# Two layers of attention and experts on one core: expert rows summed by TensorE, layer 1's transposes placed sooner, two more weight units of each further expert tile split, gate vectors loaded later

## Chip, cores, metric

One core of a Trainium2 chip runs the whole program. The metric is the device time of one execution in microseconds, as a median of several runs. The engines are TensorE (PE in the profile; PEld is its weight loading), VectorE (DVE), ScalarE (ACT), GpSimd (POOL) and SyncE (SP, which here only starts DMAs).

## What is computed

One inference step of two layers over 640 rows of 1024 columns: 128 prompt rows and 512 latent rows. Per layer:

```python
sh1, sc1, gt1, sh2, sc2, gt2 = modulation(cond, w_mod, b_mod)
h = rms_norm(x, g_norm1) * (1 + sc1) + sh1
... = split_projection(h @ w_in)          # q, k, v of two attentions, two gates
x = x + gt1 * (mixed @ w_out)
h2 = rms_norm(x, g_norm2) * (1 + sc2) + sh2
x = x + gt2 * moe(h2)                     # 16 experts, 2 per row, weighted

hid = silu(h @ w_gate[e]) * (h @ w_up[e])   # per expert, 1024 -> 256
out = out + combine[..., e:e+1] * (hid @ w_down[e])
```

All of it is fp32. Each row has two experts, so it has two result rows whose sum is the output of `moe`; `gt2` is the "gate vector" that multiplies this sum.

## The kernel before

**Matmuls.** A product that must be exact to fp32 is made in one of two ways: as a plain fp32 matmul, or as `pass3` (L1786 to L1790), three passes over values split in two parts, hi·hi, lo·hi and hi·lo. Weights come from memory in units of 128x1024 values (512 KB), started by SyncE. ScalarE makes the high part of a unit (a copy, L814), VectorE the low part (unit minus high part, L1162). TensorE then takes one unit as two blocks, six passes.

**The experts.** The rows of an expert are gathered in tiles of 128. There are 25 tiles a layer: one *base* tile for each of the 16 experts and nine *further* tiles (`over` in the code), for experts with more rows, in the fixed order base, further, base, base, further, ..., base, further. A tile has four units of gate and up weights (k = 0 to 3) and two of down weights (k = 4, 5). For a base tile all are split. For a further tile, whose expert is known only at run time, only the down units are (ScalarE L1069, VectorE L1547); gate and up are eight plain fp32 matmuls (L2115). TensorE's loop over the tiles n is written out as: gate and up of n, transposes of the gathered rows of n+1 (L2092), down of n−1, transposes of `hid` of n (L2143). ScalarE's is: high parts of the next base tile's units 0 to 3, silu of n (L1113), copies of the rows of n+1 (L1093), unit 4, eviction of half of down n−1 (`ysb`, L1104), high part of the transposed `hid` (L1121), unit 5. VectorE follows the same order: low parts, `hid` = silu times up (L1674), low parts of the rows (L1633, base tiles only), the other half of the eviction (L1645), low part of `hid` (L1688). Each engine runs its instructions in order.

**Loads and stores.** SyncE starts the base weights two base tiles ahead, and the six units of the next further tile (L604 to L608) behind the weights that wait for the gate/up of the first base tile after the last further one. GpSimd gathers rows and stores the weighted result rows of each tile (L781), one tile behind. After the last tile SyncE loads the rows back, two for each of the five token tiles t = 0 (prompt) to 4 (`Y1[t]`, `Y2[t]`, L568).

**Behind a layer's experts.** VectorE adds the two rows of t = 0 (L1286), GpSimd those of t = 1 to 4 (L795). VectorE multiplies by the gate vector (`gt`, L1292) and adds to x (L1296). In the last layer SyncE then writes x out. In layer 0 the head of layer 1 follows: ScalarE squares (L877), takes the root (L881) and writes normalized rows (L885), TensorE transposes these (L1714), ScalarE and VectorE evict and split them (L891 to L897, L1272), and TensorE projects tile by tile with the four units of the first chunk of `w_in`. `head_unit` (L1869) says ahead of which unit k of tile t the transposes of tile t+1 stand: k = 1 in layer 0 (behind one unit), k = 3 in layer 1 (behind three). ScalarE's evictions of tile t−1 (L910, L911) stand ahead of the normalized rows of tile t+1. The second pair of gate vectors is loaded by GpSimd in the middle of a layer, ahead of the experts (L752 to L759).

## Time and profile before

| what | value |
|---|---|
| median of 3 runs | 1765.75 us (1765.42 to 1767.76) |
| the profiled execution | 1770.82 us, its span 1769.0 us |
| TensorE's granted clock, mean | 0.958 |
| busy: TensorE / VectorE / ScalarE / GpSimd | 1621.6 / 1091.1 / 858.3 / 228.9 us |
| experts of layer 0 | about 617 to 877 us |
| rows back, sums, head of layer 1 | about 877 to 945 us |
| experts of layer 1 | about 1481 to 1737 us |
| tail | 1737 to 1769 us |

The share of an engine's busy time says how near it is to be the bound on average. Where an engine is idle, the square bracket behind a timeline row says for how long and what ended it.

### The profile page before, as it was taken

What the parts mean: (1) busy time and instruction counts of PE and PEld (TensorE: products, weight loads), DVE (VectorE), ACT (ScalarE), POOL (GpSimd) and SP (SyncE); (2) the same over time, 40 slices, a digit from 0 to 9 for tenths busy, and PEclk for the clock granted to TensorE, in tenths of its full rate; (3) what the DMA queues carried; (4) which work ended last, traced back from release to release, by engine and by line L of the source; (5) the groups of instructions that cost most, each with busy time, mean ns of one, the idle gap of its engine ahead of it and who ended that gap; (6) DMA issues with size and microseconds to landing.
All of it is one profiled execution on the core that took longest, in us unless ns stands there. A gap on an engine that the chain in (4) does not pass through costs nothing.

```text
span 1769.0 us, 22472 instructions
## 1 busy us (share of the span) xinstructions
PE 1621.6 (92%) x8352; PEld 1227.1 (69%) x8352; DVE 1091.1 (62%) x1909; ACT 858.3 (49%) x1537; POOL 228.9 (13%) x265
## 2 busy tenths in 40 slices
PE   3999999999999799999669999999999995999992
PEld 0777777777887577777447677777778883777771
DVE  2476656346465678787676556444556566878765
ACT  4544553355423257676554445344552233767660
POOL 1000000011100112222120000001110001222212
PEclk9999999999999799999879999999999996999996
DMA  9531225434646689999635411453435545999974
GB/s 343 194 127 53 72 98 165 149 115 148 227 140 253 241 336 356 378 354 372 219 123 196 167 37 60 152 200 106 153 118 195 203 158 186 336 377 354 383 288 188
DMA packets 106779, 368.00 MB, mean 208 GB/s; under 512 B 20384, under 2 KB 20448, under 8 KB 106160
## 3 DMA queue, kind: packets, MB, share of 16 engines
q1 hardware_dynamic: 76752, 279.48, 43.3%
q0 software_dynamic: 29776, 84.48, 13.5%
q10 hardware_dynamic: 144, 2.62, 0.4%
q8 instruction: 67, 1.10, 0.3%
q14 instruction: 40, 0.33, 0.1%
HBM read 347.03 MB, written 49.45 MB: 224 GB/s over the span
## 4 chain that ended last, share of the span: by engine, by line
PE 88%; DVE 5%; DMA 3%; ACT 2%; SPq 1%; issue 1%; POOL 0%; POOLq 0%; DVEq 0%; ACTq 0%
PE ps L1788 21%; PE ps L1790 20%; PE ps L1789 20%; PE ps L2115 7%; PE ps L1780 5%; PE ps L2092 3%; PE ps L1937 2%; PE ps L1919 2%; PE ps L1752 2%; PE ps L1997 2%; PE ps L1971 1%; PE ps L2045 1%; SPq L532 1%; DMA raw_p<-w_stream 1%; DMA xg<-h_d,inv_i 1%
## 5 line engine op out<-in xcount | busy, mean ns | idle before, releaser
L1162 DVE TENSOR_TENSOR lo<-raw,hi 128x1024 fp32r<-128x1024 f32 x298 | 352.7, 1220 | 100.1 <-ACT hi L814 99.9
L1788 PE MATMUL ps<-hi,hT_hi 128*128 128x512 f32 x960 | 395.5, 412 | 20.0 <-DVE hT_lo L1272 17.0
L1790 PE MATMUL ps<-hi,hT_lo 128*128 128x512 f32 x960 | 379.0, 395 | 0.0
L1789 PE MATMUL ps<-lo,hT_hi 128*128 128x512 f32 x960 | 377.8, 394 | 0.0
L814 ACT ACTIVATE hi<-raw 128x1024 fp32r<-128x1024 f32 x298 | 299.2, 1055 | 135.2 <-DMA raw<-w_stream 135.2
L1788 PEld LDWEIGHTS ps<-hi,hT_hi 128*128 128x128 f32 x960 | 182.5, 190 | 79.5 <-issue 25.0
L1790 PEld LDWEIGHTS ps<-hi,hT_lo 128*128 128x128 f32 x960 | 182.5, 190 | 41.0
L1789 PEld LDWEIGHTS ps<-lo,hT_hi 128*128 128x128 f32 x960 | 183.4, 191 | 33.4
L2115 PE MATMUL ps<-over,xT 128*128 128x512 f32 x288 | 126.6, 592 | 0.0
L1788 PE MATMUL ps<-hi,xT_hi 128*128 128x512 f32 x256 | 105.2, 411 | 3.0 <-DVE xT_lo L1633 3.0
L781 POOL DMA_INDIRECT ye_d<-ysb,row_i x50 | 56.7, 1134 | 370.8 <-DVE ysb L1645 330.2
L1789 PE MATMUL ps<-lo,xT_hi 128*128 128x512 f32 x256 | 101.8, 398 | 0.0
L1790 PE MATMUL ps<-hi,xT_lo 128*128 128x512 f32 x256 | 101.6, 397 | 0.0
L2115 PEld LDWEIGHTS ps<-over,xT 128*128 128x128 f32 x288 | 53.3, 190 | 60.3 <-issue 60.3
L994 ACT ACTIVATE e_da<-ps,neg_m 128x640 f32<-128x640 f32 (+1 forms) x80 | 55.9, 705 | 73.1 <-DVE neg_m L1424 73.0
L1424 DVE TENSOR_REDUCE neg_m<-ps 128x1 f32<-128x640 f32 (+1 forms) x80 | 53.7, 713 | 58.3 <-PE ps L1926 38.3
L1113 ACT ACTIVATE silu_g<-ps 128x256 f32<-128x256 f32 x50 | 19.2, 384 | 115.2 <-PE ps L1790 79.8
L1277 DVE TENSOR_REDUCE ssum<-sq 128x8 f32<-128x512 f32 x40 | 27.4, 686 | 75.0 <-ACT stg L911 75.0
L910 ACT ACTIVATE sq<-ps 128x512 f32<-128x512 f32 x40 | 23.9, 596 | 101.1 <-PE ps L1790 101.1
L850 ACT ACTIVATE pT_na<-ps 128x384 f32<-128x384 f32 (+1 forms) x80 | 31.8, 447 | 75.8 <-PE ps L1780 75.8
L766 POOL DMA_INDIRECT xg<-h_d,inv_i x50 | 57.2, 1144 | 78.9 <-issue 32.4
L2092 PEld LDWEIGHTS ps<-ident,xg 128*128 128x128 f32 x400 | 47.3, 142 | 24.3 <-DMA xg<-h_d,inv_i 11.8
(289 smaller groups left out, 2814.8 us busy)
## 6 DMA issues: line engine op xcount, KB each, us to landing
raw<-w_moe SPq DMA_DIRECT2D x192, 512.0 KB, 7.0
raw<-w_stream SPq DMA_DIRECT2D x112, 512.0 KB, 4.2
over<-w_moe SPq DMA_DIRECT2D x108, 512.0 KB, 8.1
raw_m<-w_stream SPq DMA_DIRECT2D x70, 512.0 KB, 5.5
bias_na<-na_bias POOLq DMA_DIRECT2D x32, 384.0 KB, 3.3
sg<-sg_d POOLq DMA_DIRECT2D x8, 1280.0 KB, 9.3
y<-ye_d SPq DMA_DIRECT2D x20, 512.0 KB, 8.1
raw_p<-w_stream SPq DMA_DIRECT2D x16, 512.0 KB, 16.0
```

The source lines that it names most:

```text
L766: po.indirect_dma_start(xg[n % 2][:], None, h2_d, bass.IndirectOffsetOnAxis(inv_i[:, XD_COL[n]:XD_COL[n] + 1], 0), bounds_check=NT * P - 1 ...
L781: po.indirect_dma_start(ye_d, bass.IndirectOffsetOnAxis(row_i[:, XD_COL[n]:XD_COL[n] + 1], 0), ysb[n % 2][:], None, bounds_check=2 * NT * ...
L814: act.activation(hi[s][:], raw[s][:], ACT.Copy).then_inc(is_hi.sem, 1)
L994: act.activation(e_da[:, i % 2, m, 0:nk], ps_flat[:, m * 1024:m * 1024 + nk], ACT.Exp, bias=neg_m[:, 2 * (i % 2) + m:2 * (i % 2) + m + 1], ...
L1162: dve.tensor_tensor(lo[s][:], raw[s][:], hi[s][:].bitcast(F32), ALU.subtract).then_inc(is_lo.sem, 1)
L1424: dve.tensor_reduce(neg_m[:, c:c + 1], ps_flat[:, m * 1024:m * 1024 + nk], AX.X, ALU.max, negate=True).then_inc(mx_done.sem, 1)
L1780: ins = pe.transpose(ps[:, 5 + n % 2, j * P:(j + 1) * P], src, ident[:])
L1788: pe.matmul(out, w_hi, m_hi, start=first, stop=False)
L1789: pe.matmul(out, w_hi, m_lo, start=False, stop=False)
L1790: return pe.matmul(out, w_lo, m_hi, start=False, stop=last)
L2092: ins = pe.transpose(ps[:, 5 + j, q * P:(q + 1) * P], xg[n % 2][:, c * P:(c + 1) * P], ident[:])
L2115: ins = pe.matmul(ps[:, 0, :], xT[:, kc, :], over[k][:, j * 512:(j + 1) * 512], start=(kc == 0), stop=(kc == KC - 1))
```

## The change

It has four parts. (1) Units 2 and 3 of each further tile are split as well: kc 0 to 3 of its gate/up stay plain fp32, kc 4 to 7 become `pass3`, with the second half of the rows split too. (2) The second pair of gate vectors is loaded later, on GpSimd's queue between the last but one and the last store of rows, behind a wait for the last further tile's gate/up; the buffers of the two new high parts lie over these vectors. (3) GpSimd's sums are gone. TensorE makes them for t = 1, 2 behind layer 0 and for t = 1 to 4 behind layer 1 (`sum_rows`, four plain fp32 matmuls with the identity a tile, into PSUM, from which the multiplication by the gate vector reads); VectorE makes the others. (4) In layer 1 the transposes of tile t+1 stand ahead of k = 1, as in layer 0.

```diff
+        over_hi = [at(f"over_hi{2 + i}", [P, 2 * 512], F32R, kb) for i, kb in enumerate((20, 24))] + over_hi
...
+        SUMMED = [(1, 2), (1, 2, 3, 4)]
+        def sum_bank(t):
+            return 0 if t in (3, 4) and t % 2 else 2
...
-                        po.wait_ge(xu_done.sem, xu_done.at(l, NT - 1))
-                        for cond in range(2):
-                            load_vec(gt[:, cond, :], 5, cond, gate_loaded)
...
+                po.wait_ge(o_used.sem, o_used.at(l, (N_OVER - 1) * MU + 3))
+                for cond in range(2):
+                    load_vec(gt[:, cond, :], 5, cond, gate_loaded)
                 store_rows(MOE_TILES - 1)
-                for t in range(1, NT):
-                    po.wait_ge(gathered[t].sem, gathered[t].at(l, 1))
-                    po.tensor_tensor(Y1[t][:], Y1[t][:], Y2[t][:], ALU.add).then_inc(y_sum.sem, 1)
...
-                        dst = xT_hi if IS_BASE[n] else xT
+                        dst = xT_hi if IS_BASE[n] or j == 1 else xT
...
-                    if after is not None and IS_BASE[after]:
-                        for k in range(4):
+                    if after is not None:
+                        for k in range(0 if IS_BASE[after] else 2, 4):
                             moe_hi(after, k)
                     act.wait_ge(*unit_used(l, n, 3))
                     act.activation(silu_g[:], ps[:, 0, 0:D_EXP], ACT.Silu).then_inc(silu_done.sem, 1)
...
+                    if t in SUMMED[l]:
                         dve.wait_ge(y_sum.sem, y_sum.at(l, t - 1))
+                        b = sum_bank(t)
+                        return chained(dve.tensor_tensor(Y1[t][:], ps_flat[:, b * 512:(b + 2) * 512], gt[:, GI(t), :],
+                                                         ALU.mult))
...
-                    if nxt is not None and IS_BASE[nxt]:
-                        for k in range(4):
+                    if nxt is not None:
+                        for k in range(0 if IS_BASE[nxt] else 2, 4):
                             moe_lo(nxt, k)
...
+            def sum_rows(l, t):
+                if t == 1:
+                    pe.wait_ge(y_act.sem, y_act.at(l, MOE_TILES - 1))
+                    pe.wait_ge(y_dve.sem, y_dve.at(l, MOE_TILES - 1))
+                else:
+                    pe.wait_ge(x_ready.sem, x_ready.at(l, t - 2 if t in (3, 4) else t - 1))
+                pe.wait_ge(gathered[t].sem, gathered[t].at(l, 1))
+                for j in range(2):
+                    cs = slice(j * 512, (j + 1) * 512)
+                    pe.matmul(ps[:, sum_bank(t) + j, :], ident[:], Y1[t][:, cs], start=True, stop=False)
+                    ins = pe.matmul(ps[:, sum_bank(t) + j, :], ident[:], Y2[t][:, cs], start=False, stop=True)
+                ins.then_inc(y_sum.sem, 1)
...
-                    if k == (1 if l == 0 else KQ["w_in"] - 1) and t + 1 < NT:
+                    if k == 1 and t + 1 < NT:
                         head_rows_in(l, t + 1)
...
+                            sum_rows(l - 1, 1)
                             head_rows_in(l, 0)
+                            sum_rows(l - 1, 2)
...
-                            pe.wait_ge(o_loaded[k].sem, o_loaded[k].at(l, SCHED[n][1]))
+                            if k < 2:
+                                pe.wait_ge(o_loaded[k].sem, o_loaded[k].at(l, SCHED[n][1]))
+                            else:
+                                pe.wait_ge(is_lo.sem, is_lo.at(l, msplit(n, k)))
+                            if k == 2:
+                                pe.wait_ge(xt_lo.sem, xt_lo.at(l, XT_LO[n]))
                             for j in range(2):
                                 kc = 2 * k + j
-                                ins = pe.matmul(ps[:, 0, :], xT[:, kc, :], over[k][:, j * 512:(j + 1) * 512],
-                                                start=(kc == 0), stop=(kc == KC - 1))
+                                cs = slice(j * 512, (j + 1) * 512)
+                                if k < 2:
+                                    ins = pe.matmul(ps[:, 0, :], xT[:, kc, :], over[k][:, cs], start=(kc == 0), stop=False)
+                                else:
+                                    ins = pass3(ps[:, 0, :], xT_hi[:, kc, :], xT_lo[:, kc, :], over_hi[k - 2][:, cs],
+                                                over_lo[k - 2][:, cs], False, kc == KC - 1)
...
+            for t in SUMMED[DEPTH - 1]:
+                sum_rows(DEPTH - 1, t)
```

What it moves is seen in the order of instructions on each engine. First ScalarE in the expert loop, at a base tile whose next tile is a further one (`silu_g` is this base tile's; the first `hi` rows are its own down units, `xT` the next tile's rows). Before:

```order
L814 ACTIVATE hi_233<-raw_231 128x1024 [waits w_loaded10]
L1104 ACTIVATE ysb_248<-ps,w_slot 128x512 [waits o_used]
L1121 ACTIVATE hidT_hi<-ps 128x256 [waits ht_done]
L814 ACTIVATE hi_236<-raw_234 128x1024 [waits w_loaded11]
L1113 ACTIVATE silu_g<-ps 128x256 [waits w_used3]
L1093 ACTIVATE xT<-ps 128x512 [waits xt_done] x2
L814 ACTIVATE hi_63<-raw_61 128x1024 [waits w_loaded4]
```

and after:

```order
L818 ACTIVATE hi_236<-raw_234 128x1024 [waits w_loaded11]
L1073 ACTIVATE over_hi_247<-over_239 128x1024 [waits o_loaded2]
L1073 ACTIVATE over_hi_248<-over_240 128x1024 [waits o_loaded3]
L1117 ACTIVATE silu_g<-ps 128x256 [waits w_used3]
L1097 ACTIVATE xT<-ps 128x512 [waits xt_done]
L1097 ACTIVATE xT_hi<-ps 128x512 [waits xt_done]
L818 ACTIVATE hi_63<-raw_61 128x1024 [waits w_loaded4]
```

Two copies that wait for the further tile's units 2 and 3 stand ahead of silu; VectorE has their two subtractions ahead of `hid` in the same way. SyncE's order is the same in both.

Then TensorE at the start of layer 1 (`y_0` and `y_1` are rows of token tiles 0 and 1, `hi_51` to `hi_60` units of `w_in`). Before:

```order
L1714 MATMUL ps<-ident,y_0_146 128x128 [waits xn_ready]
L1714 MATMUL ps<-ident,y_0_146 128x128 x7
L1788 MATMUL ps<-hi_51,hT_hi 128x512 [waits w_lo,h_lo]
...
L1788 MATMUL ps<-hi_57,hT_hi 128x512
L1789 MATMUL ps<-lo_56,hT_hi 128x512
L1790 MATMUL ps<-hi_57,hT_lo 128x512
L1714 MATMUL ps<-ident,y_1_147 128x128 [waits hf_dve,hf_act,xn_ready]
L1714 MATMUL ps<-ident,y_1_147 128x128 x7
L1788 MATMUL ps<-hi_60,hT_hi 128x512 [waits w_lo]
```

and after:

```order
L1745 MATMUL ps<-y_1_147,ident 128x512 [waits gathered1,y_dve,y_act]
L1746 MATMUL ps<-y_1_152,ident 128x512
...
L1720 MATMUL ps<-ident,y_0_146 128x128 [waits xn_ready]
L1720 MATMUL ps<-ident,y_0_146 128x128 x7
L1745 MATMUL ps<-y_2_148,ident 128x512 [waits gathered2,x_ready]
L1746 MATMUL ps<-y_2_153,ident 128x512
...
L1807 MATMUL ps<-hi_51,hT_hi 128x512 [waits w_lo,h_lo]
...
L1720 MATMUL ps<-ident,y_1_147 128x128 [waits hf_dve,hf_act,xn_ready]
L1720 MATMUL ps<-ident,y_1_147 128x128 x7
L1807 MATMUL ps<-hi_54,hT_hi 128x512 [waits w_lo]
```

The sums of tiles 1 and 2 stand on either side of the first transposes, and the transposes of the second tile stand behind one unit (`hi_51`) instead of three.

## Rows read from the trace of the kernel before

**Rows 1.** The page, chain that ended last: shares of the span by engine.

```profile
PE 88%; DVE 5%; DMA 3%; ACT 2%; SPq 1%; issue 1%; POOL 0%; POOLq 0%; DVEq 0%; ACTq 0%
```

**Rows 2.** Stretches: us, busy (count) PE, PEld, DVE, ACT, POOL; clock, DMA share, GB/s.

```profile
617.00:877.00 260.00, 251.40 (x1122) 184.49 (x1122) 193.81 (x241) 170.15 (x241) 53.70 (x48) 0.98 0.88 336
908.90:918.90 10.00, 8.23 (x32) 6.43 (x32) 6.47 (x14) 6.00 (x13) 0.00 (x0) 0.83 0.00 0
928.90:937.40 8.50, 6.74 (x32) 5.18 (x32) 4.11 (x12) 6.04 (x14) 1.33 (x2) 1.00 0.39 152
1737.00:1769.00 32.00, 0.00 (x0) 0.00 (x0) 19.50 (x11) 0.00 (x0) 12.23 (x5) 0.53 0.64 246
```

**Rows 3.** Timeline of PE, layer 0's experts: start us, us, engine, line, operation.

```profile
642.09 0.40 PE L1789 MATMUL ps<-lo,xT_hi 128*128 128x512 f32 x1
647.08 0.39 PE L1790 MATMUL ps<-hi,xT_lo 128*128 128x512 f32 x1
660.65 7.03 PE L2115 MATMUL ps<-over,xT 128*128 128x512 f32 x16
667.52 1.04 PE L2092 MATMUL ps<-ident,xg 128*128 128x128 f32 x8
```

**Rows 4.** Unit 3's load (issued 650.4, 1543.3, 1690.5; last: us to landing); hid's transposes.

```profile
over<-w_moe SPq DMA_DIRECT2D x1, 512.0 KB, 8.6
over<-w_moe SPq DMA_DIRECT2D x1, 512.0 KB, 7.9
over<-w_moe SPq DMA_DIRECT2D x1, 512.0 KB, 9.3
660.44 0.38 PE L2143 MATMUL ps<-ident,hid 128*128 128x128 f32 x2
1553.49 0.38 PE L2143 MATMUL ps<-ident,hid 128*128 128x128 f32 x2
1700.56 0.38 PE L2143 MATMUL ps<-ident,hid 128*128 128x128 f32 x2
```

**Rows 5.** Groups: count | busy us, mean ns | idle before it, releaser.

```profile
L1547 DVE TENSOR_TENSOR over_lo<-over,over_hi 128x1024 fp32r<-128x1024 f32 x36 | 44.1, 1226 | 12.8 <-ACT over_hi L1069 10.4
L1069 ACT ACTIVATE over_hi<-over 128x1024 fp32r<-128x1024 f32 x36 | 38.2, 1061 | 0.0
L1674 DVE TENSOR_TENSOR hid<-ps,silu_g 128x256 f32<-128x256 f32 x50 | 21.0, 420 | 63.8 <-ACT silu_g L1113 63.8
```

**Rows 6.** Timeline of ACT at that base tile; in brackets the idle time before.

```profile
657.00 0.38 ACT L1113 ACTIVATE silu_g<-ps 128x256 f32<-128x256 f32 x1 [3.96 <-PE ps L1790]
```

**Rows 7.** Timeline of PE and ACT at layer 1's first chunk.

```profile
898.65 0.80 PE L1788 MATMUL ps<-hi,hT_hi 128*128 128x512 f32 x1 [4.63 <-DVE hT_lo L1272]
908.90 0.50 PE L1788 MATMUL ps<-hi,hT_hi 128*128 128x512 f32 x1 [1.76 <-DVE hT_lo L1272]
928.92 0.50 PE L1788 MATMUL ps<-hi,hT_hi 128*128 128x512 f32 x1 [1.76 <-DVE hT_lo L1272]
931.96 1.15 ACT L885 ACTIVATE y<-x,nr 128x1024 f32<-128x1024 f32 x1 [1.46 <-DVE nr L1253]
933.16 1.09 PE L1714 MATMUL ps<-ident,y 128*128 128x128 f32 x8
937.41 0.50 PE L1788 MATMUL ps<-hi,hT_hi 128*128 128x512 f32 x1 [1.75 <-DVE hT_lo L1272]
```

**Rows 8.** Timeline of the tail.

```profile
1747.35 11.51 POOL L795 TENSOR_TENSOR y<-y,y 128x1024 f32<-128x1024 f32 x4 [9.23 <-DMA y<-ye_d]
1750.04 3.35 DVE L1292 TENSOR_TENSOR y<-y,gt 128x1024 f32<-128x1024 f32 x1 [2.23 <-POOL y L795]
1763.51 1.22 DVE L1292 TENSOR_TENSOR y<-y,gt 128x1024 f32<-128x1024 f32 x1
1764.77 1.23 DVE L1296 TENSOR_TENSOR x<-x,y 128x1024 f32<-128x1024 f32 x1
```

**Rows 9.** Timeline of POOL: the last store of rows, layer 0.

```profile
875.09 0.97 POOL L781 DMA_INDIRECT ye_d<-ysb,row_i  x1 [5.51 <-DVE ysb L1645]
```

More of the change, by code:

```diff
@@ L69 @@
 N_OVER_BEFORE = [n - N_BASE_BEFORE[n] for n in range(MOE_TILES)]
+XT_LO = [2 * b + o for b, o in zip(N_BASE_BEFORE, N_OVER_BEFORE)]
 XD_COL = [n if kind == "base" else N_EXP + n for kind, n in SCHED]
@@ L75 @@
 for _n in range(MOE_TILES):
-    if _n + 1 < MOE_TILES and IS_BASE[_n + 1]:
-        SPLITS += [("e", _n + 1, k) for k in range(4)]
+    if _n + 1 < MOE_TILES:
+        SPLITS += [("e", _n + 1, k) for k in range(0 if IS_BASE[_n + 1] else 2, 4)]
     if _n >= 1:
@@ L315, in program @@
         over = [at(f"over{s}", [P, 2 * 512], F32, kb) for s, kb in enumerate(over_kb)]
-        over_lo = [at(f"over_lo{s}", [P, 2 * 512], F32R, kb) for s, kb in enumerate(over_kb[4:])]
+        over_lo = [at(f"over_lo{s}", [P, 2 * 512], F32R, kb) for s, kb in enumerate(over_kb[2:])]
+        over_hi = [at(f"over_hi{2 + i}", [P, 2 * 512], F32R, kb) for i, kb in enumerate((20, 24))] + over_hi
         xg = [in_lo("xg0", [P, D], F32, 8), at("xg1", [P, D], F32, 56)]
@@ L445, in program @@
         inv_ready = Signal("inv_ready", 1)
-        y_sum = Signal("y_sum", NT - 1)
         etab_ready = Signal("etab_ready", 1)
@@ L452, in program @@
         xt_act = Signal("xt_act", 2 * MOE_TILES)
-        xt_lo = Signal("xt_lo", 2 * N_EXP)
+        xt_lo = Signal("xt_lo", 2 * N_EXP + N_OVER)
         silu_done = Signal("silu_done", MOE_TILES)
@@ L463, in program @@
         x_ready = Signal("x_ready", NT)
+        y_sum = Signal("y_sum", 2)
         def mslot(n, s):
@@ L1068, in moe_hi @@
                         act.wait_ge(o_loaded[k].sem, o_loaded[k].at(l, SCHED[n][1]))
-                        act.activation(over_hi[k - 4][:], over[k][:], ACT.Copy).then_inc(is_hi.sem, 1)
+                        act.activation(over_hi[k - 2][:], over[k][:], ACT.Copy).then_inc(is_hi.sem, 1)
                         return
@@ L1281, in mix_rows, with gate_rows @@
                 def mix_rows(l, t):
-                    if t >= 1:
+                    dve.wait_ge(gathered[t].sem, gathered[t].at(l, 1))
+                    after(chained(dve.tensor_tensor(Y1[t][:], Y1[t][:], Y2[t][:], ALU.add)))
+                def gate_rows(l, t):
+                    if t in SUMMED[l]:
                         dve.wait_ge(y_sum.sem, y_sum.at(l, t - 1))
-                        return
-                    dve.wait_ge(gathered[0].sem, gathered[0].at(l, 1))
-                    after(chained(dve.tensor_tensor(Y1[0][:], Y1[0][:], Y2[0][:], ALU.add)))
-                def gate_rows(l, t):
+                        b = sum_bank(t)
+                        return chained(dve.tensor_tensor(Y1[t][:], ps_flat[:, b * 512:(b + 2) * 512], gt[:, GI(t), :],
+                                                         ALU.mult))
                     mix_rows(l, t)
@@ L1546, in moe_lo @@
                         dve.wait_ge(is_hi.sem, is_hi.at(l, msplit(n, k)))
-                        dve.tensor_tensor(over_lo[k - 4][:], over[k][:], over_hi[k - 4][:].bitcast(F32),
+                        dve.tensor_tensor(over_lo[k - 2][:], over[k][:], over_hi[k - 2][:].bitcast(F32),
                                           ALU.subtract).then_inc(is_lo.sem, 1)
@@ L1630, in x_lo @@
                 def x_lo(n):
-                    for j in range(2):
+                    for j in range(0 if IS_BASE[n] else 1, 2):
                         dve.wait_ge(xt_act.sem, xt_act.at(l, 2 * n + j))
@@ L1674, in _ @@
                     dve.tensor_tensor(hid[:], ps[:, 0, D_EXP:2 * D_EXP], silu_g[:], ALU.mult).then_inc(hid_done.sem, 1)
-                    if nxt is not None and IS_BASE[nxt]:
+                    if nxt is not None:
                         x_lo(nxt)
@@ L2096, in gate_up @@
                     if IS_BASE[n]:
-                        pe.wait_ge(xt_lo.sem, xt_lo.at(l, 2 * N_BASE_BEFORE[n] + 1))
+                        pe.wait_ge(xt_lo.sem, xt_lo.at(l, XT_LO[n] + 1))
                     else:
@@ L2135, in down @@
                                 ins = pass3(ps[:, 2 + c, :], hidT_hi[:, k, :], hidT_lo[:, k, :],
-                                            over_hi[k][:, c * 512:(c + 1) * 512], over_lo[k][:, c * 512:(c + 1) * 512],
+                                            over_hi[2 + k][:, c * 512:(c + 1) * 512], over_lo[2 + k][:, c * 512:(c + 1) * 512],
                                             k == 0, k == 1)
```

## The prediction

> **What bounds the kernel now.** I read the chain of waits first, because it says whose work sets the end. [rows 1] gives TensorE 88% of it, VectorE 5% and the DMAs 3%: time taken from TensorE counts, unless TensorE is made to wait instead. The busy table by stretch comes next [rows 2]. Its first line is the expert stage of layer 0, 260 us: TensorE works 251.4 of them at a granted clock of 0.98, VectorE 193.8, ScalarE 170.2, and the DMA engines are 88% busy. So an operation more on VectorE or ScalarE has room there, but anything that waits for a load has not. The next two lines are two of the five token tiles with which layer 1 begins (clock 0.83 in one, 1.00 in the other), the last is the tail, 32 us in which TensorE does nothing. The change touches all three places. The sum is made on the profiled execution (span 1769.0 us, its own time 1770.82) and added to the median 1765.75, which is 5.07 lower; the edits are differences, so I carry them over unscaled.
>
> **A, TensorE in the further tiles.** A gate/up of a further tile is 8 matmuls in plain fp32 today. From its start to that of the transposes behind it are 667.52 − 660.65 = 6.87 us [rows 3], 0.859 us each. A split matmul is three passes, and 22 of them follow one another in 647.08 − 642.09 = 4.99 us, 0.227 each, so 0.681 us. Four of the eight change over: 4 × (0.859 − 0.681) = 0.71 us a tile, × 18 tiles = **−12.8 us**, all on the engine that sets the end.
>
> **B, the new waits for the two split units.** Units 2 and 3 of the next further tile are now copied by ScalarE ahead of silu of the base tile before it, and subtracted by VectorE ahead of hid of that tile. Both engines go in order, so silu, hid and everything behind them (the gathered rows' copies, the evictions of down) stand behind the landing of unit 3. SyncE's order is as before. In the first such tile unit 3 is issued at 650.4 and needs 8.6 us, so it lands at 659.0; TensorE transposes hid at 660.44 [rows 4]. Behind the landing come the copy of unit 3 (1.06 us), its subtraction (1.23; silu runs beside it) and hid (0.42) [rows 5]: 2.7 us, so hid is there at 661.7, and TensorE waits 1.27. Today it doesn't wait there: silu ran at 657.00, on a ScalarE that had been idle for 3.96 us [rows 6]. The same sum for the others (landing + 2.7 − start of the transposes) gives 0.42 in the best (1543.3 + 7.9 + 2.7 − 1553.49) and 1.94 in the last (1690.5 + 9.3 + 2.7 − 1700.56). There are fourteen of them, seven a layer, with a sum of 21.0 us; the first further tile of a layer is loaded long ahead and the last one's predecessor has time to spare, so these add nothing. A later TensorE does not help: SyncE issues these loads behind weights that wait for the gate/up of the base tile two before, so they move along with TensorE. Bounds: 14 × 0.42 = 6 at the least row, 14 × 1.94 = 27 at the greatest. I take **+21.0**.
>
> **C, VectorE's and ScalarE's added work.** Per further tile two copies (2.1 us) and on VectorE two subtractions (2.5) and one half of the rows' low parts (128x512, half the elements of a subtraction, so an estimate of 0.6 us). By the first line of [rows 2] a layer's nine tiles would bring VectorE from 194 to some 222 of 260 us: hidden, **0**. If the cover failed where TensorE now also waits for the low part of the rows, 0.6 × 18 = +11; against this speaks that TensorE first has four fp32 matmuls (3.4 us) to do.
>
> **D, the head of layer 1.** The transposes of token tile t+1 now stand behind the first of tile t's four weight units, not behind the third. In the tile that starts at 928.92 their rows come from ScalarE at 931.96 + 1.15 = 933.1, 4.2 us after the start, and TensorE had just come to them (933.16) [rows 7]. ScalarE's order is not changed: that copy still stands behind the evictions of the tile before. So TensorE will stop after one unit (6 passes of A, 1.4 us), wait 2.8 us, and then do the transposes (0.8 of their 1.09, the rest lying beside the next matmul) and three units (4.1): 9.1 us, with no wait for the low parts at the end (the next tile starts 937.41 − 933.16 = 4.25 us after its transposes today, so it could at 8.45). Today a tile takes 8.5 us at full clock, with a wait of 1.75 at its end, and 10.0 where the clock fell to its lower level, 1.2 GHz, behind that wait [rows 2, 7]. Four tiles took 937.41 − 898.65 = 38.8 us; after the change it is 4 × 9.1 = 36.4 if the clock stays, and 1.5 more for each tile in which it falls behind the wait, which is longer than today's: 42.4. The start: GpSimd's additions go, beside which VectorE is slower (its gate 3.35 us in place of 1.22, [rows 8]), and that gives back some 2 us; but TensorE does the sum of tile 1 before the first transposes and that of tile 2 before the first unit, each 4 fp32 matmuls, 3.4 us at full clock by [rows 3] and 6.9 at half. I take the start as 1 us sooner and the clock as falling in most of the tiles: **+2**, bounds −4 and +6.
>
> **E, the tail.** Today GpSimd adds the rows of tiles 1 to 4 from 1747.35 on, 11.51 us in all, and VectorE's gate and addition follow; x of the last tile is done at 1764.77 + 1.23 = 1766.0 [rows 8]. After: tile 1's sum on TensorE starts at 1747.3 too, but on an engine that does nothing from before 1737 on, in a stretch of clock 0.53 [rows 2]: 5.0 to 6.9 us, to 1753; gate and addition 2.45, to 1755.5; tile 2 uses the same banks and waits for that, to 1759 to 1762; tile 3 and 4 3.4 each behind it, 1766 to 1769; gate and addition 2.45: 1768.5 to 1771.5. At full clock throughout it would be 1747.3 + 3.4 + 2.45 + 3 × 3.4 + 2.45 = 1765.8, no change; at half clock throughout 1747.3 + 4 × 6.9 + 4.9 = 1779.8. I take **+4**, since the row nearest to it is a tail at 0.53 and the waits between sums are 2.45; bounds 0 and +14.
>
> By the Trainium skill, "SBUF — State Buffer", section "SBUF: two separate sides", VectorE and GpSimd share a pair of ports that is locked for a whole instruction when both read two operands from SBUF. The trace agrees: VectorE's gate took 3.35 us beside GpSimd's additions and 1.22 after them [rows 8]. By that rule alone the tail would end 3 × 2.1 = 6 us sooner and the sum would be 10 us lower than with my +4.
>
> **F, the gate vectors.** Two loads stand on GpSimd's queue ahead of the last store of rows. Each occupies the queue like that store, about 1 us, and the store, at 875.09, came after 5.51 us of waiting [rows 9], so they pass in that wait. They share the DMA engines with the store: **+0.5**, bounds 0 and +4.
>
> **Sum.** −12.8 + 21.0 + 0 + 2 + 4 + 0.5 = **+14.7**, 1765.75 + 14.7 = 1780.5 us.
>
> **Rivals.** First, *the split units land in time*: if unit 3 came 2 us sooner, the waits of B would vanish. It decides at a landing 2.7 us before the transposes of hid. For it speaks that the best of the fourteen is only 0.42 short; against it that the engines are 88% busy and all fourteen are short. It gives −12.8 + 2 + 4 + 0.5 = −6.3, 1759.5 us, faster than before. Chance 0.13. Second, *TensorE's clock falls behind the new waits*: in the head a wait of 1.76 us was followed by a lower clock in the tile at 908.90 and by none in that at 928.92, at a price of 10.0 − 8.5 = 1.5 us [rows 2, 7]; six of the fourteen waits of B are 1.75 or longer. That is 6 × 1.5 = +9 on the forecast, 1789.5; with all fourteen 1801.5. Chance 0.16. Third, *the freed VectorE sets the time*: without GpSimd beside it VectorE's three slowed operations shrink by 2.1 us each in the tail, the sums run at full clock behind the landings, and head and start bring their −4. The tail then ends 6 sooner at best: −12.8 + 21 − 4 − 6 + 0.5 = −1, 1764.5; with TensorE's chain of sums as worked out at full clock (0 for the tail) 1770.5. Against it: sum, gate, addition and the next sum follow one another. Chance 0.13, half of it at the upper end. That the change does not do what it says is not open: the order of the instructions shows each part.
>
> **Numbers.** Forecast 0.58, rivals 0.13, 0.16 and 0.13. A difference of 0.2%, 3.5 us, is about what a measurement of this kernel can tell from no change. Faster: the first rival and a little of the third, 0.14. Same: most of the lower half of the third, 0.07. Slower: the rest, 0.79. The range leaves out half of the first rival, below 1759, and the part of the second above 1793: **1759 to 1793**.
>
> **What the profile after would show.** A further gate/up of 6.2 us in place of 6.87 (A); waits of TensorE at the transposes of hid ahead of a further tile, 0.4 to 1.9 us, with hid as what ended them (B); a gap of some 2.8 us behind the first unit of each of layer 1's first tiles, ended by ScalarE's normalized rows, and none at the tile's end (D); the last addition to x at 1770 on the old scale (E). The forecast is wrong if the transposes of hid are not waited for, or if the clock's rows fall well below 0.98 in the expert stages.

## The result, and the profile after

The changed kernel takes 1790.39 us (median; 1782.79 to 1795.47), the kernel before 1765.98 in the same comparison: a ratio of 1.0123, with a 95% interval of 1.0101 to 1.0144. It is slower by 24.4 us. The profiled execution of the changed kernel took 1786.27 us, its span is 1784.5: 15.5 us longer than that of before.

Where these 15.5 us lie, by TensorE's start times in both traces:

| stretch | before, us | after, us | difference |
|---|---|---|---|
| experts of layer 0 (first gate/up pass to last down pass) | 251.3 | 260.1 | +8.8 |
| from there to the first unit of layer 1 | 27.15 | 24.5 | −2.6 |
| from there to the experts of layer 1 | 586.25 | 584.5 | −1.8 |
| experts of layer 1 | 250.2 | 257.2 | +7.0 |
| last down pass to the end | 33.9 | 38.05 | +4.15 |

The same stretches in the table by window (columns as in [rows 2]): the two expert stages, two tiles of the head, and the tail.

```profile
620.00:880.50 260.50, 246.15 (x1150) 189.33 (x1150) 211.76 (x263) 180.64 (x251) 69.88 (x49) 0.99 0.89 333
1489.00:1746.80 257.80, 244.69 (x1146) 188.82 (x1146) 209.09 (x258) 177.11 (x248) 72.40 (x49) 0.99 0.84 314
904.70:913.60 8.90, 8.57 (x40) 6.39 (x38) 6.08 (x15) 6.35 (x13) 0.00 (x0) 1.00 0.01 2
924.20:934.80 10.60, 8.18 (x33) 6.46 (x32) 7.59 (x16) 6.25 (x12) 0.56 (x1) 0.84 0.44 185
1747.00:1784.50 37.50, 15.86 (x32) 6.55 (x32) 14.10 (x12) 0.56 (x1) 1.02 (x1) 0.81 0.62 237
```

TensorE's clock is 0.99 in both expert stages: in the changed kernel it fell there behind one wait (shown below). In the head it is 1.00 in one tile and 0.84 in another, as in [rows 2].

**A further tile** (timeline of TensorE; compare [rows 3] and the first start in [rows 4]):

```profile
691.14 0.44 PE L2173 MATMUL ps<-ident,hid 128*128 128x128 f32 x2 [1.67 <-DVE hid L1680]
691.42 3.60 PE L2143 MATMUL ps<-over,xT 128*128 128x512 f32 x8
694.45 0.80 PE L1807 MATMUL ps<-over_hi,xT_hi 128*128 128x512 f32 x1
697.61 1.03 PE L2113 MATMUL ps<-ident,xg 128*128 128x128 f32 x8
```

From 691.42 to 697.61 are 6.19 us in place of 6.87: 0.68 saved, and the same in 15 of the 18 tiles (the last tile of each layer, behind which no transposes stand, saves 0.7 together with the passes behind it; the third exception follows below). But ahead of it TensorE was idle for 1.67 us, and what ended that is hid. The chain behind this wait, first the load of unit 3 (issued at 679.8, us to landing last), then ScalarE, then VectorE:

```profile
over<-w_moe SPq DMA_DIRECT2D x1, 512.0 KB, 8.6
```

```profile
687.15 1.06 ACT L1073 ACTIVATE over_hi<-over 128x1024 fp32r<-128x1024 f32 x1 [5.13 <-DMA over<-w_moe]
688.43 1.07 ACT L1073 ACTIVATE over_hi<-over 128x1024 fp32r<-128x1024 f32 x1 [0.21 <-DMA over<-w_moe]
689.40 0.36 ACT L1117 ACTIVATE silu_g<-ps 128x256 f32<-128x256 f32 x1
```

```profile
688.25 2.51 DVE L1553 TENSOR_TENSOR over_lo<-over,over_hi 128x1024 fp32r<-128x1024 f32 x2 [4.95 <-ACT over_hi L1073]
690.67 0.42 DVE L1680 TENSOR_TENSOR hid<-ps,silu_g 128x256 f32<-128x256 f32 x1
```

Unit 3 lands at 688.4; ScalarE had been idle for 5.13 us waiting for unit 2 and then again for unit 3, and only behind the two copies comes silu, at 689.40 (the row that answers to [rows 6], where silu ran as soon as TensorE was done). VectorE's two subtractions end at 690.7, hid at 691.1. All waits of this kind in the profile (us in total, times, longest):

```profile
PE ps L2173 <- DVE hid L1680: 24.4, 15, 2.3
```

Behind one of these waits, 1.89 us long, TensorE's clock fell to its lower level, 1.2 GHz, for a stretch. The further tile behind it (the start of its fp32 matmuls, then its window with the columns of [rows 2]):

```profile
753.00 5.29 PE L2143 MATMUL ps<-over,xT 128*128 128x512 f32 x8
753.00:760.87 7.87, 7.87 (x22) 4.33 (x21) 7.83 (x9) 5.85 (x8) 3.45 (x2) 0.78 0.96 383
```

It took 7.87 us in place of 6.19, at a clock of 0.78: 1.7 us lost. TensorE waited for nothing inside it. The waits of 2.33 and 2.26 us were not followed by a fall.

**Head and tail.** TensorE at the start of layer 1: the first transposes and the sum of tile 2; then those of a later tile, which wait for ScalarE's normalized rows.

```profile
898.87 1.04 PE L1720 MATMUL ps<-ident,y 128*128 128x128 f32 x8
901.61 1.13 PE L1745 MATMUL ps<-y,ident 128*128 128x512 f32 x2 [1.70 <-DVE x L1302]
916.03 1.09 PE L1720 MATMUL ps<-ident,y 128*128 128x128 f32 x8 [2.43 <-ACT y L889]
```

In the tail (all engines): the gate vectors, the last store, the first sum and what followed it, the last addition.

```profile
1744.64 1.19 POOL L685 DMA_DIRECT2D gt<-mod_d  x2
1748.48 1.02 POOL L786 DMA_INDIRECT ye_d<-ysb,row_i  x1 [2.64 <-DVE ysb L1651]
1760.49 2.04 PE L1745 MATMUL ps<-y,ident 128*128 128x512 f32 x2 [13.65 <-DMA y<-ye_d]
1765.82 1.22 DVE L1293 TENSOR_TENSOR y<-ps,gt 128x1024 f32<-128x1024 f32 x1 [5.13 <-PE ps L1746]
1768.36 1.13 PE L1745 MATMUL ps<-y,ident 128*128 128x512 f32 x2 [2.58 <-DVE x L1302]
1780.22 1.23 DVE L1302 TENSOR_TENSOR x<-x,y 128x1024 f32<-128x1024 f32 x1
```

### The profile page after: what moved, and what is told of

It reads as the page before. It is cut to its first block and busy times, and to the rows that moved or that the text cites. A ratio compares the mean times of both kernels' runs of the same rounds, so it can differ in the third digit from the quotient of the medians.

```text
span 1784.5 us, 22818 instructions
## 1 busy us (share of the span) xinstructions
PE 1633.0 (92%) x8472; PEld 1247.8 (70%) x8472; DVE 1129.0 (63%) x1965; ACT 892.6 (50%) x1573; POOL 242.0 (14%) x257
## 5 line engine op out<-in xcount | busy, mean ns | idle before, releaser
L1553 DVE TENSOR_TENSOR over_lo<-over,over_hi 128x1024 fp32r<-128x1024 f32 x72 | 87.7, 1224 | 76.8 <-ACT over_hi L1073 73.7
L786 POOL DMA_INDIRECT ye_d<-ysb,row_i x50 | 72.1, 1441 | 350.3 <-DVE ysb L1651 326.8
L1073 ACT ACTIVATE over_hi<-over 128x1024 fp32r<-128x1024 f32 x72 | 75.8, 1060 | 82.4 <-DMA over<-w_moe 82.4
L771 POOL DMA_INDIRECT xg<-h_d,inv_i x50 | 77.0, 1540 | 78.0 <-issue 32.6
L2143 PE MATMUL ps<-over,xT 128*128 128x512 f32 x144 | 66.5, 605 | 0.0
L2113 PE MATMUL ps<-ident,xg 128*128 128x128 f32 x400 | 52.7, 275 | 10.7 <-DMA xg<-h_d,inv_i 10.7
```

The source lines that it names most:

```text
L771: po.indirect_dma_start(xg[n % 2][:], None, h2_d, bass.IndirectOffsetOnAxis(inv_i[:, XD_COL[n]:XD_COL[n] + 1], 0), bounds_check=NT * P - 1 ...
L786: po.indirect_dma_start(ye_d, bass.IndirectOffsetOnAxis(row_i[:, XD_COL[n]:XD_COL[n] + 1], 0), ysb[n % 2][:], None, bounds_check=2 * NT * ...
L1073: act.activation(over_hi[k - 2][:], over[k][:], ACT.Copy).then_inc(is_hi.sem, 1)
L1553: dve.tensor_tensor(over_lo[k - 2][:], over[k][:], over_hi[k - 2][:].bitcast(F32), ALU.subtract).then_inc(is_lo.sem, 1)
L2143: ins = pe.matmul(ps[:, 0, :], xT[:, kc, :], over[k][:, cs], start=(kc == 0), stop=False)
```

## Experiments

Each is compared with runs of the kernel before made beside it; the medians of these lay between 1766 and 1768 us.

**The changed kernel again.**

> The changed kernel once more, nothing left out. It is the baseline of the runs beside it, and shows whether its times scatter (they lay between 1783 and 1795 us) because the waits ahead of the transposes of hid change in length from run to run, or because of the clock. If the waits (theory): those of the 14 base tiles ahead of a further tile sum to 24 to 30 us in the profile, at a granted clock above 0.97 in both expert stages, and a longer time goes with a larger sum. If the clock (rival): the sum stays at 25.6 us and the clock of an expert stage lies below 0.95 in a longer run.

Measured: 1789.72 us (1787.19 to 1794.25), the profiled execution 1790.88. The waits for hid in that profile:

```profile
PE ps L2173 <- DVE hid L1680: 27.4, 14, 2.8
```

27.4 us against 24.4 in an execution 4.6 us shorter; the clock is 0.967 and 0.966. In the second one the clock fell in two further tiles (7.90 us each, behind waits of 1.94 and 2.83 us) and not in one, which is 1.7 us more. 3.0 and 1.7 are together 4.7. So the scatter of this kernel, larger than that of before, goes with the waits and with the clock behind them, as far as two profiles can tell.

**The splits alone, and all but the splits.**

> The kernel before with the split of units 2 and 3 alone and the later load of the gate vectors that it needs; the sums are GpSimd's and the transposes of layer 1 stand ahead of the fourth unit, as before. Theory: expert stages 7 to 9 us longer than before, each, and nothing else but 1.5 us of a slower last store: 1766 + 16 + 1.5 = 1783 us (1778 to 1790). Rival (the loss lies in the sums and the earlier transposes): 1766 - 12 = 1754.

Measured: 1791.27 us, ratio 1.015 (1.0122 to 1.0178). The expert stages are 12.4 and 7.5 us longer than before, the end behind the last down pass 1.65 us. The splits with their late gate vectors make the whole loss by themselves; it is 8 us more than I expected.

> The changed kernel without the split of units 2 and 3 (gate/up of a further tile is again eight plain fp32 matmuls); the sums by TensorE, the earlier transposes and the late gate vectors stay. Theory: expert stages as before; start and head of layer 1 some 2.5 us shorter, tail 4 us longer: 1766 to 1770 us. Rival (the splits bring their 12 us and the rest costs): about 1798.

Measured: 1772.69 us, ratio 1.003 (1.0009 to 1.005). The expert stages are as before (250.05 and 250.6 us), the way to the first unit of layer 1 is 26.1 us (27.15 before), the tail 38.2 (33.9). So sums, transposes and gate vectors together cost some 6 us, most of it in the tail; I had expected 4 at the most. The two parts add up to 31 us, the whole change costs 23 beside the same baseline. The late gate vectors, 1.5 us, are in both parts; the rest is of the size by which the expert stages of the changed kernel differ between its two profiles (517.4 and 523.5 us in sum), and no run settles it.

**The splits behind hid.** The first attempt to take the wait away:

```diff
-                    if after is not None:
-                        for k in range(0 if IS_BASE[after] else 2, 4):
+                    if after is not None and IS_BASE[after]:
+                        for k in range(4):
                             moe_hi(after, k)
                     act.wait_ge(*unit_used(l, n, 3))
                     act.activation(silu_g[:], ps[:, 0, 0:D_EXP], ACT.Silu).then_inc(silu_done.sem, 1)
                     if after is not None:
                         x_in_act(after)
+                    if after is not None and not IS_BASE[after]:
+                        for k in range(2, 4):
+                            moe_hi(after, k)
```

and the same on VectorE, behind `x_lo`.

> One thing is altered against the changed kernel: ScalarE copies units 2 and 3 of the next further tile behind silu and behind the copies of the gathered rows, and VectorE subtracts them behind hid and the low parts of the rows, not ahead of silu and hid. Theory (the cost is that silu and hid stand behind a landing): the waits ahead of hid's transposes go from 25.6 us to under 2, the gate/up of a further tile stays at 6.2 us in place of 6.87, each expert stage becomes some 6 us shorter than in the kernel before, and the time is 1762 us (1757 to 1768). Rival (the wait for the landing only moves into the further tile, which needs the split units 3.0 us after its start): some 1 us of wait remains in each of 14 tiles, 1774 to 1778. Second rival (the loss lies in the tail and the head): the time stays above 1785.

Measured: 1793.67 us, ratio 1.0162 (1.0145 to 1.0178). None of the expectations: the waits for hid are gone and the time is not better. What TensorE waits for in the experts of layer 0 now:

```profile
PE ps L2119 <- DMA xg<-h_d,inv_i: 9.2, 4, 2.9
PE ps L1813 <- DVE xT_lo L1642: 2.9, 5, 0.8
PE ps L2179 <- DVE hid L1683: 0.4, 1, 0.4
```

It waits for gathered rows. GpSimd issues a gather behind a store, and in the case ahead of a wait the store held GpSimd for 6 us (timeline of GpSimd):

```profile
669.30 6.02 POOL L786 DMA_INDIRECT ye_d<-ysb,row_i  x1 [5.57 <-DVE ysb L1654]
675.63 1.02 POOL L771 DMA_INDIRECT xg<-h_d,inv_i  x1 [0.30 <-issue]
```

Eight of the 50 stores took that long; in the kernel before the longest took 1.5 us. I took VectorE's two added subtractions to be what kept GpSimd out, and tested that together with an earlier gather.

**VectorE's added work taken away.** The subtraction of units 2 and 3 covers 2 columns of 1024, and the pass that reads the low part reads the high one.

> The late splits with VectorE's subtraction of a further tile's units 2 and 3 cut from 1024 columns to 2; TensorE's third pass reads the high part in the place of the low one, so the low parts of these units are left out of the result. Transfers and TensorE's passes stay as they are. Theory (the cost is VectorE's subtractions, by keeping GpSimd from issuing): no store above 2 us of GpSimd, TensorE's waits for gathered rows under 2 us a layer, 1760 to 1768 us. Rival (the transfers are the bound): 1788 to 1795, as with the late splits.

Measured: 1793.00 us, ratio 1.0145 (1.012 to 1.017). The theory falls: eight stores still took 6 us (two more took 2.0), and TensorE waits as before, behind the four of them in this layer.

```profile
PE ps L2120 <- DMA xg<-h_d,inv_i: 10.0, 4, 3.0
```

A store and VectorE beside it in this run (GpSimd, then VectorE):

```profile
669.14 6.03 POOL L786 DMA_INDIRECT ye_d<-ysb,row_i  x1 [5.57 <-DVE ysb L1655]
```

```profile
668.20 0.41 DVE L1701 TENSOR_TENSOR hidT_lo<-ps,hidT_hi 128x256 fp32r<-128x256 f32 x1
668.53 1.21 DVE L1557 TENSOR_TENSOR over_lo<-over,over_hi 128x1024 fp32r<-128x1024 f32 x1
669.66 4.62 DVE L1169 TENSOR_TENSOR lo<-raw,hi 128x1024 fp32r<-128x1024 f32 x4
```

and the store at the same place in the kernel before:

```profile
672.97 1.01 POOL L781 DMA_INDIRECT ye_d<-ysb,row_i  x1 [8.29 <-DVE ysb L1645]
```

```profile
672.35 0.42 DVE L1688 TENSOR_TENSOR hidT_lo<-ps,hidT_hi 128x256 fp32r<-128x256 f32 x1 [0.24 <-ACT hidT_hi L1121]
673.30 1.23 DVE L1547 TENSOR_TENSOR over_lo<-over,over_hi 128x1024 fp32r<-128x1024 f32 x1 [0.52 <-ACT over_hi L1069]
```

and a third store, again of the run without the added subtractions:

```profile
762.91 1.48 POOL L786 DMA_INDIRECT ye_d<-ysb,row_i  x1 [5.58 <-DVE ysb L1655]
```

```profile
762.31 1.21 DVE L1557 TENSOR_TENSOR over_lo<-over,over_hi 128x1024 fp32r<-128x1024 f32 x1
763.44 4.62 DVE L1169 TENSOR_TENSOR lo<-raw,hi 128x1024 fp32r<-128x1024 f32 x4
```

The store takes 1.01 us where it begins in a pause of VectorE (672.77 to 673.30, in which VectorE waits for ScalarE), and 6.03 us where it begins 0.6 us into a run of five subtractions (668.53 to 674.3): it ends some 0.9 us behind that run. The third store begins at the same place of the same run, 0.6 us behind 762.31, and takes 1.48 us: it ends 0.9 us behind the first subtraction (763.52). In the three runs with late splits (the one above, this one, and the next) 18 stores took more than 5.8 us; each began in the first subtraction of a run of five that starts with the further tile's unit 5, and ended 0.9 us behind the fifth. The other 58 stores of these runs that began in a run of five ended 0.9 us behind its first subtraction, and so did 25 in the changed kernel (1.71 us at the most). So VectorE's subtractions hold the store, some to the end of one and some to the end of the whole run.

The added subtractions are not the cause: these are the low parts of the further tile's unit 5 and of four base units, which both kernels have. What is new is that stores begin in such a run, as ScalarE and VectorE come about 1 us later against TensorE when two copies more stand ahead of the evictions (the low part of hid begins 2.2 us behind TensorE's transposes here, 668.20 − 665.96, and 1.2 before, 672.35 − 671.16). Neither the missing pause nor the place decides between 1.5 and 6 us, since the changed kernel has no pause there either; what does is open. The Trainium skill describes such a lock ("SBUF — State Buffer", section "SBUF: two separate sides"): GpSimd can't write the descriptors of its DMAs while VectorE runs an operation in a mode that takes the ports which both share. Of `tensor_tensor` with both operands in SBUF, the operation of these subtractions, the section says that it holds a GpSimd instruction which reads SBUF, but that a probe did not see it stall a DMA. Here it held these stores.

**Gathers ahead of stores.** GpSimd starts the gather of tile n+3, not n+2, ahead of the store of tile n−1:

```diff
-                    if n + 2 < MOE_TILES:
-                        rows(n + 2)
+                    if n == 0:
+                        rows(2)
+                    if n + 3 < MOE_TILES:
+                        rows(n + 3)
                     if n >= 1:
                         store_rows(n - 1)
```

On the late splits:

> The late splits (units 2 and 3 split behind silu and hid), and GpSimd starts each gather of rows one step earlier, ahead of the store of result rows that it stood behind. Theory now: with the splits late the landing is no longer waited for, but VectorE's added subtractions stand back to back with its others while GpSimd issues a store, and the store then takes 6 us of GpSimd instead of 1.1 (8 of 50 did in the late splits), so that the gather behind it lands 1.5 to 3 us after TensorE wants it. With the gather ahead of the store those waits go: TensorE's waits for gathered rows under 2 us a layer (9.2 before), time 1768 to 1778 us. Rival (the transfers as a whole are the bound, the DMA engines being 0.9 busy): the waits move to the weights and the time stays at 1788 to 1795.

Measured: 1781.75 us, ratio 1.0081 (1.0057 to 1.0104), 12 us less than without the edit but above the range. The waits for gathered rows are gone; in their place stand others, on VectorE, which is late:

```profile
PE ps L1815 <- DVE xT_lo L1644: 6.6, 8, 1.4
PE ps L2181 <- DVE hid L1685: 1.7, 4, 0.6
```

On the changed kernel:

> The changed kernel (splits ahead of silu and hid) with each gather ahead of the store. Theory: here the waits are for hid behind the landing of unit 3, which an earlier gather doesn't shorten: 1786 to 1794 us, waits for hid of 24 to 30 us as before. Rival (the gathers' lateness was the cause in the changed kernel too): 1770 to 1778.

Measured: 1809.99 us, ratio 1.025 (1.0215 to 1.0284): 20 us slower still. The earlier gathers stand beside the load of the units, and unit 3 lands later: issued at 679.7 it took 9.9 us in place of 8.6, and ScalarE's copy of it began at 689.56, not at 688.43. Every such delay is a wait for hid:

```profile
689.56 1.06 ACT L1075 ACTIVATE over_hi<-over 128x1024 fp32r<-128x1024 f32 x1 [0.23 <-DMA over<-w_moe]
```

```profile
PE ps L2175 <- DVE hid L1682: 18.5, 7, 3.2
```

18.5 us in layer 0 (12.9 in the changed kernel), 35.5 in both layers (24.4). In the mean of the fourteen tiles unit 3 took 9.7 us in place of 8.6. The waits are only half of the loss: the two expert stages are 22.4 us longer than in the changed kernel, 11.1 of it waits, and some 10 TensorE's clock, which fell behind seven of the fourteen waits here (of 2.2 to 3.3 us; the further tiles behind them took 7.8 to 7.9 us in place of 6.2) and behind one in the changed kernel. A run from which I expected no change showed the mechanism best: what stands behind the landing follows the landing.

On the kernel before:

> The kernel before with each gather ahead of the store and nothing else, as the baseline of the two runs with that edit. TensorE waits for no gather within the expert stages of the kernel before, so: no change, 1764 to 1768 us. Rival (an earlier gather takes the place of a weight unit in the queues and TensorE waits for that): 1770 or more.

Measured: 1764.31 us, ratio 0.9983 (0.9969 to 0.9996): at most a small gain. Unit 3 lands later here too, after 10.0 us in place of 8.8 in the mean of the same fourteen tiles, but the expert stages stay as they were (250.1 us each): in this kernel nothing that TensorE needs soon stands behind that landing.

**The units sooner.** The cause taken away instead of the order of the splits: SyncE starts units 0 to 3 of the next further tile ahead of four base units.

```diff
                 for n in range(MOE_TILES):
+                    if n >= 1 and not IS_BASE[n - 1] and N_OVER_BEFORE[n - 1] + 1 < N_OVER:
+                        over_weights(N_OVER_BEFORE[n - 1] + 1, 0, 4)
                     if IS_BASE[n] and N_BASE_BEFORE[n] + 2 < N_EXP:
                         weights(base_at[N_BASE_BEFORE[n] + 2], 0, 4)
...
-                        over_weights(N_OVER_BEFORE[n - 1] + 1)
+                        over_weights(N_OVER_BEFORE[n - 1] + 1, 4, MU)
```

> The changed kernel with one edit in SyncE's order: units 0 to 3 of the next further tile are started ahead of the four base units that they stood behind, so they land some 5 us sooner; units 4 and 5 stay behind them. ScalarE's and VectorE's order is the changed kernel's (splits ahead of silu and hid). Theory (what is lost is a chain that begins at the landing of units 2 and 3: silu and hid behind it, and, where these are freed, ScalarE and VectorE still late by the split and GpSimd's store caught in VectorE's run of subtractions): with the units there in time the waits for hid fall from 25 us to under 4, no store takes more than 2 us of GpSimd, and the expert stages become 5 to 7 us shorter each than before: 1764 to 1772 us. Rival (VectorE and ScalarE have too much to do with the two splits, wherever they stand): waits of TensorE for hid, for the rows' low parts or for gathered rows of 15 us or more remain, 1780 to 1790. Second rival (the base units, now later, are waited for): TensorE waits for low parts of base units.

Measured: 1760.26 us (1757.01 to 1764.84), ratio 0.9953 (0.9935 to 0.9971): 30 us less than the changed kernel, by the order of loads alone, less than the kernel before, and below the range. One store took 2.04 us, the others 1.5 at the most. TensorE's waits in the experts of layer 0, and ScalarE at a base tile whose next tile is a further one:

```profile
PE ps L1809 <- DVE xT_lo L1641: 1.4, 1, 1.4
PE ps L1809 <- DVE hidT_lo L1696: 1.3, 1, 1.3
PE ps L2175 <- DVE hid L1682: 0.6, 1, 0.6
```

```profile
681.99 2.00 ACT L1075 ACTIVATE over_hi<-over 128x1024 fp32r<-128x1024 f32 x2
685.96 0.39 ACT L1119 ACTIVATE silu_g<-ps 128x256 f32<-128x256 f32 x1 [1.97 <-PE ps L1811]
```

The copies of both units are done at 684.0 and ScalarE waits for TensorE at silu again. The expert stages (windows; columns as in [rows 2]) take 245 and 243.8 us, 6 to 7 less than before, at a DMA share of 0.92 and 0.87:

```profile
621.70:866.70 245.00, 242.96 (x1150) 189.15 (x1150) 213.46 (x263) 181.54 (x251) 65.49 (x49) 0.99 0.92 353
1478.50:1722.30 243.80, 242.35 (x1146) 188.71 (x1146) 210.87 (x258) 177.75 (x248) 66.20 (x49) 0.99 0.87 330
```

The transfers were thus not the bound, nor VectorE's and ScalarE's work.

**Towards a better kernel.** With the units sooner, gathers ahead of stores, all sums by VectorE, and the transposes at k = 3 as before:

> The run with earlier units, and beside it: each gather ahead of the store, all sums of expert rows by VectorE, the transposes of layer 1 ahead of the fourth unit as in the kernel before. Theory: the expert stages keep their gain of 5 to 7 us each, the tail is bound by VectorE's 15 operations of 1.23 us, 18.4 us from the first landing, so 3.5 us shorter than before, and the start of layer 1 some 2 us shorter: 1750 to 1758 us. Rival (VectorE is the bound in the expert stages): 1764 or more.

Measured: 1748.80 us (1746.64 to 1750.74), ratio 0.9879 (0.9842 to 0.9916), a little below the range. VectorE's first and last operation of the tail:

```profile
1727.57 1.23 DVE L1291 TENSOR_TENSOR y<-y,y 128x1024 f32<-128x1024 f32 x1 [9.18 <-DMA y<-ye_d]
1744.70 1.23 DVE L1306 TENSOR_TENSOR x<-x,y 128x1024 f32<-128x1024 f32 x1
```

15 operations in 18.4 us, none of them slowed, and no engine in between.

The kernel before with the same head, tail and gathers but no split, and the transposes at k = 2:

> The kernel before (no split of units 2 and 3, gate vectors loaded early) with each gather ahead of the store, all sums by VectorE, and layer 1's transposes ahead of the third unit. Theory: tail 3.5 us shorter; start of layer 1 2 to 3 us shorter since GpSimd's additions no longer slow VectorE; a tile of the head 8.5 us with its wait in two pieces of 1.4 and 0.8 us, behind which the clock stays: 3 us less; in all 1754 to 1758. Rival (GpSimd's additions ran beside VectorE at no loss): tail 4 us longer, 1766 to 1770.

Measured: 1755.91 us, ratio 0.9923 (0.9898 to 0.9948). The four head tiles take 35.9 us, 38.8 before. Both together:

> As the run with earlier units, earlier gathers and all sums by VectorE, with layer 1's transposes ahead of the third unit in place of the fourth. Theory: the four head tiles take 36 us in place of 39.6 (in two pieces the waits leave the clock up, as in the run on the kernel before), the rest is unchanged: 1745 us (1742 to 1748). Rival (the clock, busier before, falls behind the split waits too): 1749.

Measured: 1749.47 us (1744.45 to 1751.53), ratio 0.9888 (0.9871 to 0.9904), so no better than with k = 3. The waits did split, and the tiles take 37.1 us, 2.5 less than with k = 3 in the run before (timeline of TensorE: first unit of a tile, transposes, first unit of the next):

```profile
896.32 0.50 PE L1811 MATMUL ps<-hi,hT_hi 128*128 128x512 f32 x1 [0.39 <-DVE hT_lo L1280]
900.55 1.09 PE L1724 MATMUL ps<-ident,y 128*128 128x128 f32 x8 [1.21 <-ACT y L893]
905.69 0.50 PE L1811 MATMUL ps<-hi,hT_hi 128*128 128x512 f32 x1 [1.29 <-DVE hT_lo L1280]
```

The stretch from the first unit of layer 1 to its experts is only 0.9 us shorter, though, and between runs that differ in nothing there it varies by more (586.25 us in the kernel before, 581.94 with earlier gathers). Where the rest went is open. The time is the rival's, but not by its cause: the clock is 1.00 from the second tile on. The 1.2 us above 35.9 lie in the first tile, which took 9.7 us at a clock of 0.70, against 8.5 at 0.81 in the run on the kernel before.

## Why the prediction was right, and where not

The direction, the range and the mechanism that I named as the likeliest hold; the size does not quite: +14.7 forecast, +15.5 in the profiled execution, +24.4 in the median.

- **A** (−12.8): right. 0.68 us a tile, −12.2.
- **B** (+21.0): the mechanism is shown (the waits are there, each ended by hid; they grow when the landing is later and vanish when it is sooner), the size too small. For the tile above the sum gives 688.4 + 2.7 = 691.1, and hid's transposes began at 691.14. The idle times of the fourteen tiles sum to 23.4 us. Three things were left out. TensorE comes to the transposes sooner than before: 9.67 us behind the issue of unit 3 (679.8 to 689.47) in place of 10.06, so the loads did not move along with it as I claimed. Each wait costs some 0.2 us more than its idle time: this is counted from the end of the last matmul, 0.39 us behind its start, where the next would have followed after 0.23, and the transposes of hid take 0.06 longer behind it. And behind one wait the clock fell, for 1.7. That is 23.4 + 14 × 0.22 + 1.7 = 28.2, and the stages give 8.8 + 7.0 + 12.2 = 28.0 for B. The first further tile of layer 0, which was to add nothing, was waited for too (0.93 us), but the first passes of that stage were 1.1 us faster.
- **C** (0): right for the changed kernel, for VectorE's time. That VectorE's subtractions can hold a store of GpSimd for 6 us, and with it the gather behind it, was not in my list at all; in the late splits it cost 9.2 us of waiting in layer 0.
- **D** (+2): −2.3 instead (−2.6 to the first unit, +0.3 from there to the end of the first chunk). The wait in a tile is 2.43, forecast 2.8, and the clock fell behind it in three tiles. What I mis-sized is the start: the sum of tile 1 lies in time in which TensorE waits anyway, and the clock is up for the first tile (1.00; 0.70 to 0.81 in the last three runs, which make no sums on TensorE).
- **E** (+4): +2.3. The first sum took 5.3 us, then 2.45 and 2.58 of waiting for VectorE, as worked out; the later sums at full clock follow every 3.4 us.
- **F** (+0.5): +1.5, all in the tail. The last store issued at 1748.48 needed 3.6 us, 2.07 before. It did not wait on GpSimd's queue; the second gate vector landed at 1751.88 and the store at 1752.06. Whether it shared the DMA engines with these loads or stood behind them is not told apart.

The profile's sum came out near its span because B's shortfall of 7 and D's excess of 4.3 partly cancel, and because 2.1 us fell away in the middle of layer 1, for which I had no term (only the load of the gate vectors went from there; from the first unit of layer 1 to its experts the runs here take 579 to 587 us, with that load there and without). That is luck: the terms as measured give 17.3. The median is 9 us above the profiled execution relative to before. 4.8 of these lie in the kernel before, whose profiled execution (1770.82) was above its median (1765.98), and 4.1 in the changed one. The second execution, with a sum of waits 3 us larger and one fall of the clock more at 4.6 us more, says that B is what varies; for the longest ones (1794, 1795) there is no profile, so that part is argued. The rivals: *the units land in time* did not happen in this kernel, and made to happen (units sooner) it gave 1760, for which I had worked out 1759.5; *the clock falls* happened in small, behind one wait of fourteen, for 1.7 us where I had worked out 1.5 (behind seven of fourteen, for some 12 us, with gathers ahead of stores; the six that I had counted at 1.75 us or longer are four by the unrounded landings of the trace); the *freed VectorE* gave nothing in the tail, because sum, gate, addition and the next sum follow one another there.

## What to carry to other kernels

Work that is moved to an engine that has room still has a place in that engine's order, and what stands behind it inherits its wait: before splitting a load on a busy pipeline, subtract the time at which the consumer's neighbours need that engine from the time at which the load lands. If the landing is late, move the load and not the work; here one change in the order of SyncE's loads was worth 30 us, and moving the work was worth nothing. Price a wait of TensorE above its length: here 0.2 us more each, and 1.7 more where the clock fell behind it. Additions whose operands are all at hand in SBUF are best left on the engine that uses the result, when a hand-over to another one makes a chain.

## What was not expected of the hardware

A store issued by GpSimd took 1.01 us in a pause of VectorE, and 1.48 or 6.03 us when it began 0.6 us into the same run of five subtractions: it ended 0.9 us behind the first of them or behind the last. Gathers that were started sooner made unit 3 land about 1.1 us later (9.7 us against 8.6 in the mean of fourteen tiles) and the kernel 20 us slower, half of it by the clock behind the longer waits. The first split pass behind plain fp32 matmuls needs 0.64 us (694.45 to 695.09 in the changed kernel's trace), where the next follow every 0.23; it is offset by the fp32 half, which takes 3.03 us and not 3.44.
